# Attention stage of a decoder-layer kernel: convolution taps dealt out by the length of the query block, the sample convolution three steps later, the sample queries copied ahead of the first exponentials

## Chip, core and metric

One core of a Trainium2 chip runs the whole kernel. The metric is the device time of one execution in microseconds (us), the median over the runs shown.

## What is computed

One inference step of a decoder layer for 1024 prompt tokens and 8 x 4 sample tokens (1056 rows, stored with channels on the partitions): a half-step feed-forward block, one joint input projection that feeds latent attention (8 heads) and a depthwise convolution (512 channels, width 31), an output projection over both, a second half-step feed-forward block and a gated embedding. The change touches the part between the two projections:

```python
# prompt attention, blocks of 128 queries, causal, one softmax for each head and block
s = (einsum('bthn,bshn->bhts', q_nope[:, q0:q1], k_nope[:, :q1])
     + einsum('bthp,bsp->bhts', q_pe[:, q0:q1], kpe[:, :q1])) * SCALE
pr = softmax(where(causal, s, NEG_INF))
out = einsum('bhts,bshv->bthv', pr, v[:, :q1])

# sample attention: 4 queries of each of 8 sequences over 2048 cached latents and 4 new ones
s = (einsum('bthr,bsr->bhts', q_abs, ckv_all) + einsum('bthp,bsp->bhts', q_pe, kpe_all)) * SCALE
o = einsum('bthr,rhv->bthv', einsum('bhts,bsr->bthr', softmax(mask(s)), ckv_all), w_uv)

# convolution: 31 taps for each channel, for the prompt rows and for the sample rows
v = u[..., :512] * sigmoid(u[..., 512:])
c = depthwise_conv(concat([history, v]), conv_w) + conv_b
c = silu(layernorm(c, g_cn, b_cn))
```

Inputs and outputs are 32-bit floats.

## The kernel before

Every engine has its own program and its own in-order queue; semaphores join them, and the order of the work is written out by hand. In the trace, PE is TensorE, DVE is VectorE, ACT is ScalarE, POOL is GpSimd and SP is SyncE.

**Steps.** The heads are taken in four pairs p = 0 to 3, the queries in eight blocks i = 0 to 7 of 128. A step s = 8p + i (0 to 31, `STEPS`) is one block of one pair; each of its two heads (`hh`) has (i + 1) x 128 keys. So a step with a low i is short, one with a high i long. The work is staggered: in step s the engines make the scores of step s + 1 and finish the values of step s - 1. Below, (s, hh) names a head's part of a step, and "scores (9, 0)" is what step 9, first head, needs.

**TensorE in step s** (`attention`, line 998): scores (s + 1, 0), the transposes of (s, 0) (line 912), scores (s + 1, 1) (line 898), a sample operation, the values of step s - 1 (line 923), the transposes of (s, 1), perhaps a second sample operation. Scores of a head may be written only when the exponential of the same head of the step before has read the bank. In the last step of a pair (i = 7) there are no next scores; TensorE makes the next pair's keys, queries and values instead (`uk_tile`, `nope_tile`, `uv_tile`, lines 816 and 831), and between them scores (s + 1, 0) and (s + 1, 1).

**VectorE in step s** (loop that starts behind line 2428): `peak` (s + 1, 0), the row maximum, read from PSUM (line 2360); one tap; `scale_first`, which waits for the exponential (s + 1, 0), takes the reciprocal of its row sum (line 2366) and scales that head's probabilities (line 2373); `peak` (s + 1, 1); one tap; `inverse` (s + 1, 1), which waits for the second exponential; in steps 0 to 3 `sample_products` (line 2342); `low_av` of s - 1 (line 2379), which waits for ScalarE's `high_av`; the step's first sample operations; in steps 0 to 3 `sample_sums` (lines 2351 and 2353); what is left of the step's taps; the step's second sample operations. In the last step of a pair the taps lie between two `low_av`; then come `peak` of both heads of the next pair, `scale_first`, `inverse`, and `TAPS_HEAD` taps.

**Taps.** One tap is one multiply-add over 128 x 1024 elements (line 2301; the first of a channel group is line 2304). There are 4 x 31 = 124; 24 are made before this stage, 100 in it. `TAPS_AT[s]` is the number in step s.

**ScalarE in step s**: exponential (s + 1, 0) (line 1502), the copies of the transposes (line 1513), exponential (s + 1, 1), `high_av` (line 1528), first sample operations, the second head's copies, `scale_second` (s + 1) (line 1522), second sample operations. Ahead of the loop stand the exponentials of step 0, its `scale_second`, and eight copies of the sample queries (line 1592).

**Sample operations.** `SLOT_PLACES` deals them out, ten for each pair. In pairs 0 and 2: eight S (scores against 256 cached latents, line 954; ScalarE copies them out, line 1542, and VectorE takes their maximum, line 2388), then N in the second slot of i = 6 (scores against the new latents; VectorE adds a mask and makes the overall maximum, lines 2390 to 2394, `ss_max`), then the first T. N on ScalarE waits for `ss_max` and then makes the first sample exponential (line 1533). In pairs 1 and 3: V (values, line 986) with T (transposes, line 971), then U, W (i = 6, second slot; VectorE scales the result, line 2401) and O (i = 7). Each S and V reads cached latents that SP and POOL load (lines 465 and 467) into one of two buffers; load n starts when operation n - 2 is done.

Of the kernel before, what the change touches and what calls it, by code (L numbers as in the profile page):

```python
# [20 lines left out]
CC = CONV_CH // P  # L21
# [139 lines left out]
def block_of(s):  # L161
    return divmod(s, QB)


def proj_count(p, n):

    return Z_PRO + Z_PAIR * (p - 1) + n
# [27 lines left out]
    T_ORDER += [op for op in _second if op[0] in "TU"]  # L195
C_ORDER = [("S", g, c) if k == 0 else ("V", g, c) for g in range(2) for k in range(2) for c in range(TILES)]
GLU_TAPS = (0, 0, 0, 3, 4, 2, 0, 4, 4, 2, 2, 3)
TAPS_AT = 3 * (2, 2, 2, 2, 2, 2, 2, 10) + (2, 2, 3, 3, 3, 3, 0, 0)
TAPS_HEAD = 4


class Tally:
# [14 lines left out]
def program(nc, wstream, ffw, pairw, wpe_d, wn_d, ukT_d, xT, hist, gains, trig, ident_d, tri_d, smask_d, cache,  # L217
# [936 lines left out]
    def _(act):  # L1154
# [342 lines left out]
        def exponentials(s, hh):  # L1497

            p, i = block_of(s)
            w, u = (i + 1) * P, 2 * s + hh  # L1500
            act.wait_ge(s_max, u + 1)
            nc.scalar.activation(pr[:, s % 2, hh, 0:w], psf[:, 1024 * hh:1024 * hh + w], ACT.Exp,  # L1502
                                 bias=stat[:, 4 + u % 4:5 + u % 4], accum_out=stat[:, 8 + u % 4:9 + u % 4])\
                .then_inc(s_exp, 1)
# [11 lines left out]
        def scale_second(s):  # L1516

            p, i = block_of(s)
            w = (i + 1) * P
            u = 2 * s + 1  # L1520
            act.wait_ge(s_recip, s + 1)
            nc.scalar.activation(pr[:, s % 2, 1, 0:w], pr[:, s % 2, 1, 0:w], ACT.Copy,
                                 scale=stat[:, 12 + u % 4:13 + u % 4]).then_inc(p_norm[1], 1)
# [60 lines left out]
        def wo_high(o):  # L1584
            high(N_WO + o, (N_WO + o) % RING)

        exponentials(0, 0)
        exponentials(0, 1)
        scale_second(0)
        act.wait_ge(rope_done, GROUPS4)  # L1590
        for hd in range(HEADS):
            last = nc.scalar.activation(qabs[NOPE:K96, 2, :, DEC_T * hd:DEC_T * (hd + 1)],
                                        qpe[ROPE * (hd % 4):ROPE * (hd % 4 + 1), hd // 4, SEQ:ROWS]
                                        .rearrange("p (b t) -> p b t", b=DEC_B), ACT.Copy)
        last.then_inc(qabs_done, 1)
        for s in range(STEPS):
            p, i = block_of(s)
            ends = i == QB - 1
            slots = SLOTS_AT[s]
            if not ends:  # L1600
                exponentials(s + 1, 0)
            transposed_out(s, 0)
            if not ends:
                exponentials(s + 1, 1)
            if i:
                high_av(s - 1)
            for op in slots[0]:
                sample_step(*op)
            transposed_out(s, 1)
            if s == STEPS - 1:  # L1610
                wo_high(0)
                wo_high(1)
            if not ends:
                scale_second(s + 1)
            for op in slots[1]:
                sample_step(*op)
            if ends and p < PAIRS - 1:
                k_out(proj_count(p + 1, 0), 1, 0)
                q_out(proj_count(p + 1, 1), 0, 0)
                q_out(proj_count(p + 1, 2), 2, 1)  # L1620
                q_out(proj_count(p + 1, 3), 3, 2)
            if ends:
                high_av(s)
            if ends and p < PAIRS - 1:
                exponentials(s + 1, 0)
                exponentials(s + 1, 1)
                v_out(proj_count(p + 1, 4), 1, 0)
                scale_second(s + 1)
                v_out(proj_count(p + 1, 5), 3, 1)
                k_out(proj_count(p + 1, 6), 1, 1)  # L1630
# [145 lines left out]
    def _(ve):  # L1776
# [642 lines left out]

        ve.wait_ge(hist_in, 16 * CC)  # L2420
        ve.wait_ge(pair_ready, T_FF2)
        convolve(1)
        peak(0, 0)
        peak(0, 1)
        scale_first(0)
        inverse(0, 1).then_inc(s_recip, 1)
        convolve(1)
        moved(2)
        for s in range(STEPS):
            p, i = block_of(s)  # L2430
            ends = i == QB - 1
            slots = SLOTS_AT[s]
            more = TAPS_AT[s]
            if not ends:
                peak(s + 1, 0)
                convolve(1)
                scale_first(s + 1)
                peak(s + 1, 1)
                convolve(1)
                inverse(s + 1, 1).then_inc(s_recip, 1)  # L2440
                more -= 2
            if s < CC:
                sample_products(s)
            if i:
                low_av(s - 1)
            for op in slots[0]:
                sample_step(*op)
            if s < CC:
                sample_sums(s)
            convolve(max(more, 0))  # L2450
            if s == STEPS - 2:
                channel_sums()
            if s == STEPS - 1:
                centre(0)
            for op in slots[1]:
                sample_step(*op)
            if s == STEPS - 1:
                centre(1)
                centre(2)
            if ends:  # L2460
                low_av(s)
            if ends and p < PAIRS - 1:
                peak(s + 1, 0)
                peak(s + 1, 1)
                scale_first(s + 1)
                inverse(s + 1, 1).then_inc(s_recip, 1)
                convolve(TAPS_HEAD)
        ve.wait_ge(av_hi, STEPS + 1)
# [296 lines left out]
```

## Time and profile before

| | us |
|---|---|
| time, median of 3 runs | 2184.48 |
| lowest and highest of them | 2182.82, 2185.47 |
| time of the profiled execution | 2184.74 |
| its span, first to last instruction | 2182.9 |
| the attention stage in it | 949 to 1206 |

The span is 1.84 us short of the profiled execution's time, which is 0.26 us above the median. The profile gives for each engine its busy time, for each stretch the busy time of every engine and the clock that TensorE was granted, and for each instruction its start, its duration and, in square brackets, how long its engine stood idle before it and what ended that. A line of the timeline with xN is N like instructions run together; its duration is that of all.

### The profile page before, as it was taken

How to read it: one execution, taken by the hardware profiler on the slowest of the kernel's cores; microseconds unless marked ns; L12 is line 12 of the kernel's file. 1: busy time of each engine (PE TensorE's matmuls, PEld its weight loads, DVE VectorE, ACT ScalarE, POOL GpSimd, SP SyncE). 2: the span in 40 equal slices, each digit the busy share in tenths (PEclk: the TensorE clock that was granted, in tenths of full speed). 3: DMA queues.
4: the chain of work that ended last, by engine and by line, in shares of the span. 5: the costliest groups of instructions: out<-in, count | busy, mean ns of one | idle time of the engine just before them, and what ended most of it. 6: DMA issues, size and time to landing. Idle time of an engine off the chain costs nothing.

```text
span 2182.9 us, 38171 instructions
## 1 busy us (share of the span) xinstructions
PE 2108.1 (97%) x13636; PEld 1995.2 (91%) x13636; DVE 1546.2 (71%) x2478; ACT 805.1 (37%) x1437; POOL 96.3 (4%) x158
## 2 busy tenths in 40 slices
PE   7999999999999999988999899999999999999897
PEld 7999999999999899855655799999999999999896
DVE  8866666766766766668787747776676776676767
ACT  7333223233222324146565534333322223322625
POOL 0000000000000000022232100000000000000000
PEclk9999999999999999999999999999999999999998
DMA  4121111122111232047454401111111111111202
GB/s 143 39 58 58 38 38 58 39 57 58 39 47 50 93 111 88 23 140 125 137 170 130 153 25 34 54 44 58 53 38 44 53 43 58 58 38 58 78 30 80
DMA packets 81847, 149.32 MB, mean 68 GB/s; under 512 B 14306, under 2 KB 36259, under 8 KB 81507
## 3 DMA queue, kind: packets, MB, share of 16 engines
q1 hardware_dynamic: 72338, 121.14, 18.7%
q0 software_dynamic: 8192, 25.54, 4.3%
q10 hardware_dynamic: 1232, 1.54, 0.2%
q8 instruction: 51, 0.84, 0.2%
q14 instruction: 34, 0.27, 0.0%
HBM read 137.76 MB, written 10.42 MB: 68 GB/s over the span
## 4 chain that ended last, share of the span: by engine, by line
PE 82%; DVE 11%; ACT 3%; DMA 1%; issue 1%; POOLq 0%; POOL 0%; ACTq 0%; DVEq 0%; SPq 0%
PE ps L635 26%; PE ps L636 26%; PE ps L637 26%; DVE cacc L2301 3%; DVE stat L2360 1%; PE ps L816 1%; PE ps L898 1%; ACT pr L1502 1%; DMA h<-in_xT 1%; DVE rstd L1798 1%; DVE h L1955 1%; PE ps L912 1%; DVE wlo L1781 1%; DVE pr L2373 1%; DMA raw<-in_wstream 0%
## 5 line engine op out<-in xcount | busy, mean ns | idle before, releaser
L635 PE MATMUL ps<-n_hi,blo 128*128 128x352 f32 x1312 | 425.0, 324 | 8.2 <-DVE n_lo L2101 7.6
L637 PE MATMUL ps<-n_hi,bhi 128*128 128x352 f32 x1312 | 421.4, 321 | 0.0
L636 PE MATMUL ps<-n_lo,bhi 128*128 128x352 f32 x1312 | 421.3, 321 | 0.0
L635 PE MATMUL ps<-H,blo 128*128 128x352 f32 x1056 | 341.9, 324 | 4.7 <-DVE h L1955 3.4
L636 PE MATMUL ps<-L,bhi 128*128 128x352 f32 x1056 | 339.0, 321 | 0.0
L637 PE MATMUL ps<-H,bhi 128*128 128x352 f32 x1056 | 338.7, 321 | 0.0
L1947 DVE SCALAR_TENSOR_TENSOR h<-ps,h 128x352 f32<-128x352 f32 x480 | 243.4, 521 | 99.1 <-PE ps L637 94.8
L1210 ACT ACTIVATE bhi<-raw 128x512 fp32r<-128x512 f32 x264 | 164.8, 626 | 317.4 <-PE ps L637 315.2
L635 PEld LDWEIGHTS ps<-n_hi,blo 128*128 128x128 f32 x1312 | 246.7, 188 | 9.5 <-issue 8.0
L635 PE MATMUL ps<-n_hi,wlo 128*128 128x352 f32 x720 | 239.5, 333 | 16.1 <-issue 7.1
L636 PEld LDWEIGHTS ps<-n_lo,bhi 128*128 128x128 f32 x1312 | 247.4, 189 | 0.2
L637 PEld LDWEIGHTS ps<-n_hi,bhi 128*128 128x128 f32 x1312 | 246.6, 188 | 0.0
L1868 DVE TENSOR_TENSOR blo<-raw,bhi 128x512 fp32r<-128x512 f32 x264 | 177.8, 687 | 94.2 <-ACT bhi L1210 90.5
L637 PE MATMUL ps<-n_hi,whi 128*128 128x352 f32 x720 | 233.7, 325 | 0.0
L636 PE MATMUL ps<-n_lo,whi 128*128 128x352 f32 x720 | 233.1, 324 | 0.0
L1216 ACT ACTIVATE bhi<-bsum 128x512 fp32r<-128x512 f32 x120 | 75.1, 632 | 417.9 <-DVE bsum L1895 197.3
L635 PE MATMUL ps<-xh_T,blo 128*128 128x352 f32 x640 | 206.4, 323 | 0.0
L636 PE MATMUL ps<-xl_T,bhi 128*128 128x352 f32 x640 | 205.2, 321 | 0.0
L637 PE MATMUL ps<-xh_T,bhi 128*128 128x352 f32 x640 | 204.9, 320 | 0.0
L635 PEld LDWEIGHTS ps<-H,blo 128*128 128x128 f32 x1056 | 198.6, 188 | 6.2 <-DVE h L1955 4.3
L636 PEld LDWEIGHTS ps<-L,bhi 128*128 128x128 f32 x1056 | 198.8, 188 | 0.1
L637 PEld LDWEIGHTS ps<-H,bhi 128*128 128x128 f32 x1056 | 198.3, 188 | 0.0
(231 smaller groups left out, 3281.6 us busy)
## 6 DMA issues: line engine op xcount, KB each, us to landing
raw<-in_ffw SPq DMA_DIRECT2D x264, 256.0 KB, 2.7
raw<-in_wstream SPq DMA_DIRECT2D x35, 512.0 KB, 3.7
tT<-in_cacheT SPq DMA_DIRECT2D x64, 144.0 KB, 3.2
tT<-in_cacheT POOLq DMA_DIRECT2D x64, 144.0 KB, 3.3
tN<-in_cache SPq DMA_DIRECT2D x64, 128.0 KB, 2.8
tN<-in_cache POOLq DMA_DIRECT2D x64, 128.0 KB, 3.1
hsave<-h POOLq DMA_DIRECT2D x3, 1408.0 KB, 6.3
h<-hsave SPq DMA_DIRECT2D x3, 1408.0 KB, 13.0
```

What stands on the lines that cost most here:

```text
L635: nc.tensor.matmul(out, w_l, x_h, start=first, stop=False, skip_group_check=onto)
L636: nc.tensor.matmul(out, w_h, x_l, start=False, stop=False, skip_group_check=onto)
L637: return nc.tensor.matmul(out, w_h, x_h, start=False, stop=last, skip_group_check=onto)
L816: last = nc.tensor.matmul(out, w[:, col + c * width:col + (c + 1) * width], rhs(c), start=(c == 0), stop=(c == chunks - 1))
L898: nc.tensor.matmul(psf[:, hh * 1024 + c:hh * 1024 + e], q[:, hh, i * P:(i + 1) * P], k[:, hh, c:e], start=True, stop=(e < w))
L912: last = nc.tensor.transpose(ps[:, 4 + n % 2, (j - c) * P:(j - c + 1) * P], pr[:, s % 2, hh, j * P:(j + 1) * P], ident[:, :])
L1210: nc.scalar.activation(bhi[(a.slot + k) % BLKS][:, :], half_raw[x], ACT.Copy).then_inc(blk_hi, 1)
L1216: nc.scalar.activation(bhi[w][:, :], s4[:, :] if k == 6 else bsum[w][:, :], ACT.Copy).then_inc(blk_hi, 1)
L1502: nc.scalar.activation(pr[:, s % 2, hh, 0:w], psf[:, 1024 * hh:1024 * hh + w], ACT.Exp, bias=stat[:, 4 + u % 4:5 + u % 4], accum_out=stat[ ...
L1868: nc.vector.tensor_tensor(blo[w][:, :], src, bhi[w][:, :].bitcast(f32), ALU.subtract).then_inc(blk_ready, 1)
L1947: nc.vector.scalar_tensor_tensor(out=h[:, o, rows(r)], in0=bank(4 + y % 4), scalar=0.5, in1=h[:, o, rows(r)], op0=ALU.mult, op1=ALU.add).t ...
L2301: last = nc.vector.scalar_tensor_tensor(out=out, in0=src, scalar=w, in1=written[c][1], op0=ALU.mult, op1=ALU.add)
```

## The change

The table of taps has few in short steps and many in long ones (sum over a pair's steps: 20, 27, 27 and 15, where the table of before has 24, 24, 24 and 16 and the list of taps is empty two short of that), three taps at the head of pairs 1 to 3 where it was four, and before step 0 both taps stand behind `inverse` (0, 1), where one stood ahead of `peak` (0, 0). A step with no tap takes both row maxima first; a step with one has none in front of `inverse`. The sample convolution's four channel groups go from steps 0 to 3 to steps 3 to 6. On ScalarE the eight copies of the sample queries stand ahead of the first exponentials.

```diff
-TAPS_AT = 3 * (2, 2, 2, 2, 2, 2, 2, 10) + (2, 2, 3, 3, 3, 3, 0, 0)
-TAPS_HEAD = 4
+TAPS_AT = (0, 1, 1, 1, 1, 2, 2, 12) + 2 * (0, 1, 2, 2, 3, 4, 5, 10) + (0, 1, 2, 3, 4, 4, 1, 0)
+TAPS_HEAD = 3
@@ ScalarE
-        exponentials(0, 0)
-        exponentials(0, 1)
-        scale_second(0)
         act.wait_ge(rope_done, GROUPS4)
         for hd in range(HEADS):
             last = nc.scalar.activation(qabs[NOPE:K96, 2, :, DEC_T * hd:DEC_T * (hd + 1)],
                                         qpe[ROPE * (hd % 4):ROPE * (hd % 4 + 1), hd // 4, SEQ:ROWS]
                                         .rearrange("p (b t) -> p b t", b=DEC_B), ACT.Copy)
         last.then_inc(qabs_done, 1)
+        exponentials(0, 0)
+        exponentials(0, 1)
+        scale_second(0)
@@ VectorE
         ve.wait_ge(pair_ready, T_FF2)
-        convolve(1)
         peak(0, 0)
         peak(0, 1)
         scale_first(0)
         inverse(0, 1).then_inc(s_recip, 1)
-        convolve(1)
+        convolve(2)
         moved(2)
@@ in each step
                 peak(s + 1, 0)
-                convolve(1)
-                scale_first(s + 1)
-                peak(s + 1, 1)
-                convolve(1)
+                if more:
+                    convolve(1)
+                    scale_first(s + 1)
+                    peak(s + 1, 1)
+                else:
+                    peak(s + 1, 1)
+                    scale_first(s + 1)
+                if more > 1:
+                    convolve(1)
                 inverse(s + 1, 1).then_inc(s_recip, 1)
                 more -= 2
-            if s < CC:
-                sample_products(s)
+            if 3 <= s < 3 + CC:
+                sample_products(s - 3)
             if i:
                 low_av(s - 1)
             for op in slots[0]:
                 sample_step(*op)
-            if s < CC:
-                sample_sums(s)
+            if 3 <= s < 3 + CC:
+                sample_sums(s - 3)
             convolve(max(more, 0))
```

## Rows read from the trace of the kernel before

**Rows 1.** Page: busy time, share of the span and instructions of each engine.

```profile
PE 2108.1 (97%) x13636; PEld 1995.2 (91%) x13636; DVE 1546.2 (71%) x2478; ACT 805.1 (37%) x1437; POOL 96.3 (4%) x158
```

**Rows 2.** Busy time by stretch: the stage, then steps 0, 5, 9, 13, 25.

```profile
core 0: us, PE busy (x) PEld busy (x) DVE busy (x) ACT busy (x) POOL busy (x), PEclk, DMA share, GB/s
949.00:1206.00 257.00, 233.95 (x1999) 144.90 (x2000) 215.31 (x335) 155.28 (x383) 74.36 (x130) 0.97 0.59 153
...
953.22:959.85 6.63, 5.46 (x32) 2.80 (x33) 6.49 (x13) 3.28 (x13) 1.30 (x3) 0.54 0.34 103
...
987.51:997.10 9.59, 9.33 (x92) 5.47 (x93) 6.54 (x11) 6.68 (x15) 2.34 (x5) 1.00 0.49 134
...
1029.79:1033.89 4.10, 3.98 (x32) 1.76 (x31) 4.06 (x10) 2.73 (x8) 1.49 (x3) 1.00 0.63 188
...
1054.75:1062.78 8.03, 7.71 (x62) 4.52 (x61) 5.72 (x8) 5.23 (x11) 3.94 (x7) 1.00 0.77 239
...
1159.22:1166.12 6.90, 6.90 (x34) 3.14 (x34) 4.25 (x11) 3.93 (x12) 2.02 (x4) 0.55 0.49 139
```

**Rows 3.** Groups of VectorE's instructions in the stage: xcount, busy and mean ns.

```profile
L2301 DVE SCALAR_TENSOR_TENSOR cacc<-vext,gain,cacc 128x1024 f32<-128x1024 f32 x96 | 120.2, 1284 | 0.0
...
L2351 DVE TENSOR_REDUCE cacc<-windows 128x32 f32<-128x992 f32 x4 | 4.7, 1186 | 0.1
L2342 DVE TENSOR_TENSOR windows<-vs,gain 128x992 f32<-128x992 f32 x4 | 4.7, 1172 | 0.0
```

**Rows 4.** Timeline of ScalarE, start of the stage: start, us, instruction, xcount.

```profile
949.56 1.28 ACT L1502 ACT_TABLE_LOAD   x1
...
952.36 1.89 ACT L1592 ACTIVATE qabs<-qpe 32x32 f32<-32x32 f32 x8
```

**Rows 5.** Timeline of TensorE, steps 0 to 2: first scores, first S, last transposes.

```profile
951.46 0.67 PE L898 MATMUL ps<-k,q 96*128 96x256 f32 x2 [2.53 <-ACT pr L1502]
...
954.39 2.79 PE L954 MATMUL ps<-tT,qabs 96*32 96x256 f32 x24 [1.60 <-ACT qabs L1592]
...
967.17 0.55 PE L912 MATMUL ps<-ident,pr 128*128 128x128 f32 x3
```

**Rows 6.** Timeline of VectorE: row maximum in step 3, and two bare waits.

```profile
974.24 0.82 DVE L2360 TENSOR_REDUCE stat<-ps 128x1 f32<-128x640 f32 x1
...
1150.39 0.16 DVE L2366 RECIPROCAL stat<-stat 128x1 f32<-128x1 f32 x1 [0.33 <-ACT pr L1502]
...
1200.15 0.16 DVE L2366 RECIPROCAL stat<-stat 128x1 f32<-128x1 f32 x1 [1.27 <-ACT pr L1502]
```

**Rows 7.** Timeline of VectorE, last step of pair 0: a wait, then ten taps.

```profile
1007.79 0.29 DVE L2379 TENSOR_TENSOR n_lo<-ps,n_hi 128x128 fp32r<-128x128 f32 x1 [2.59 <-ACT n_hi L1528]
1008.00 12.04 DVE L2301 SCALAR_TENSOR_TENSOR cacc<-vext,gain,cacc 128x1024 f32<-128x1024 f32 x10
```

**Rows 8.** Timeline of TensorE, step 8: transposes that wait for ScalarE's copies.

```profile
1027.54 0.30 PE L912 MATMUL ps<-ident,pr 128*128 128x128 f32 x1 [1.03 <-ACT PT L1513]
```

**Rows 9.** Timeline of TensorE, pair 2: sample operations S1 and S3.

```profile
1096.55 1.50 PE L954 MATMUL ps<-tT,qabs 96*32 96x256 f32 x24
...
1106.92 1.50 PE L954 MATMUL ps<-tT,qabs 96*32 96x256 f32 x24 [0.53 <-DMA tT<-in_cacheT]
```

**Rows 10.** Timeline of VectorE (W of step 14) and TensorE (O of step 15).

```profile
1071.24 0.48 DVE L2401 TENSOR_SCALAR olat<-ps,stat 128x256 f32<-128x256 f32 x1
...
1074.35 0.38 PE L978 MATMUL ps<-ident,olat 128*128 128x128 f32 x2
```

**Rows 11.** Timeline of VectorE, then ScalarE: N in step 22.

```profile
1134.59 0.16 DVE L2394 TENSOR_REDUCE stat<-stat 128x1 f32<-128x9 f32 x1
...
1134.17 1.18 ACT L1522 ACTIVATE pr<-pr,stat 128x1024 f32<-128x1024 f32 x1
1135.21 0.75 ACT L1533 ACTIVATE SS<-SS,stat 128x512 f32<-128x512 f32 x1
```

**Rows 12.** Timeline of TensorE, step 23: transposes of the second head.

```profile
1136.75 1.09 PE L912 MATMUL ps<-ident,pr 128*128 128x128 f32 x8
```

## Prediction

> **What bounds the kernel now.** I read the page first: TensorE is busy for 97% of the span, so elsewhere a gain on another engine is worth nothing [rows 1]. Then the busy time by stretch, for the stage that the change touches: of its 257.0 us TensorE works 234.0 and VectorE 215.3 [rows 2]. So TensorE stands still for 23 us, and that is the ceiling of anything a better order can bring. The same view step by step says who is late. In step 9 VectorE works 4.06 of 4.10 us: a short step is VectorE's. In step 13 TensorE works 7.71 of 8.03 and VectorE only 5.72: a long step is TensorE's, and has room for about two taps. In step 0 and step 25 the granted clock is 0.54 and 0.55 of 2.4 GHz, so TensorE ran most of them at 1.2 GHz; step 25 took 6.90 us, where step 9, which is as long, took 4.10 [rows 2]. Last come the timelines, for what each wait ends on.
>
> The change moves VectorE's work from short steps to long ones. Nothing of it is removed: 100 taps at 1.28 us (1.20 in a row: ten take 12.04) and four groups of the sample convolution at 1.19 + 1.17 = 2.4 us stay [rows 3, 7]. Everything hangs on where they stand against a wait.
>
> **The change part by part.** I carry one number along: how much later (+) or earlier (-) than before the stage runs.
>
> *Start.* The eight copies take 1.89 us and now precede the load of the exponential's table, so the first exponential comes 1.89 later [rows 4]. TensorE waited 2.53 us for it already, and now waits 4.4; against that, S0 no longer waits its 1.60 for the copies [rows 5]. On VectorE one tap moves from a place where it had to wait anyway to behind `inverse` (0, 1), 1.2 us. The maximum (1, 0) comes at **+3.1**. `moved`, behind these taps, lets ScalarE write S0 out, which needs it only after the second exponential of step 1: no cost. No DMA is issued by a moved instruction, and SP's and POOL's queues stay as they are.
>
> *Steps 0 to 2.* Three sample groups go (-7.2), two taps stand for six (-4.8). But a tap between the second maximum and `inverse` was cover: VectorE now waits for that exponential. The nearest rows give 0.33 us for 128 columns and 1.27 for 1024 [rows 6]; I take 0.8, three times, +2.4 (ends +1.0 and +3.8). VectorE would stand at -6.5. TensorE can't follow: from S0 on it has no gap to speak of until the transposes that end at 967.72 [rows 5], half of that at 1.2 GHz. Scores (4, 0) follow them, 1.2 us long, so their maximum comes at 968.9 for 974.24 [rows 6]: **-5.3**.
>
> *Steps 3 to 6.* Three more groups than before (+7.2), six taps for eight (-2.4), two bare waits of about 1.1 (+2.2), and the 3.0 us that VectorE stood idle in step 5 (9.59 less 6.54 [rows 2]) are filled: **-1.3**. VectorE is the late engine here, so what was won at the start is mostly paid back.
>
> *Step 7 and the head of pair 1.* Ten taps lie between the two `low_av`, and ScalarE stands at the next exponential until they are done. Twelve are +2.4, three taps for four at the head -1.2: **-0.1** at the maximum (9, 0). The 2.59 that `low_av` waited [rows 7] stays: its end is ScalarE's queue behind N, which moves with VectorE.
>
> *Pair 1.* With no tap in step 8 the two waits of 1.03 us on ScalarE's copies there nearly go (one has its row [rows 8]; there are two of that length here and two in step 24): -1.8. From step 9 on TensorE has 0.3 us to give for each step, and the loads stand next: S3 began 8.9 us after S1 had ended, 0.53 of that waiting for the data [rows 9], and an operation of every kind is bound to that spacing. I take **-2.3** by step 14. There three taps stand ahead of W, 3.6 us; W was done at 1071.72, O needs it at 1074.35 [rows 10], so 2.6 of them are covered: **-1.5**. The head's tap: **-2.7** on VectorE.
>
> *Pair 2.* TensorE starts it at -1.5, VectorE at -2.7; the short steps give up to 1.5, the spacing of the loads takes about 1: **-2.2** at step 22. Its five taps leave three ahead of N, 3.6 us. ScalarE waits for N's maximum before the sample exponential, and behind that stand its copies of the transposes, which TensorE needs. Before, N ended at 1134.75 while ScalarE was busy until 1135.35 [rows 11], so 0.6 of the 3.6 is covered and 3.0 is paid: **+0.8** at the transposes of 1136.75 [rows 12]. The ends of this price are 0 (if ScalarE is itself later than I think) and 3.6. The head's tap: **-0.4**.
>
> *Pair 3.* The two waits at its start go (-1.8) and with them, I think, the clock's fall: step 25 is 6.9 us for the 4.1 of step 9, of which I count 2.5. The loads take 1.3. **-3.4** at its end. The tap in step 30 lies where VectorE waits 1.2 for an exponential; nothing.
>
> Sum -3.4: from a span of 2182.9 to 2179.5, and 1.84 around it make 2181.3 against 2184.74 profiled. The median lies 0.26 lower: **2181.0 us**.
>
> **The clock, row and rule.** TensorE stood still for 2.53 and 1.60 us with 1.2 us of work between, and the clock was low thereafter; in step 24 two gaps of 1.0 us did the same, in step 8 the same two gaps did not [rows 2, 5, 8]. In the sum I therefore leave it where it was at the start and take it away in pair 3. The Trainium skill, page "TensorE: Matmul & The Clock Gate", Part 1, says that "the default state is throttled, and activity releases the throttle". The trace agrees in steps 0 and 25; step 8 shows that a gap alone doesn't decide. By that rule a new standstill costs twice, itself and the slow work behind it: two of the rivals.
>
> **The rivals.**
> *The taps ahead of N cost nothing* (0.15). ScalarE is late for N anyhow, and the gains of the pairs add up: -3.4 - 3.0 = -6.4, 2178.0. For it: 23 us of standstill on TensorE [rows 2]. Against it: the rows of N, 0.6 us apart [rows 11].
> *The short steps give nothing* (0.10). If loads and TensorE set steps 8 to 13 and 16 to 21 whatever VectorE does, the ends are paid all the same: pair 0 stays at -0.1, pair 1 adds 1.0 (W's uncovered part) - 1.2, pair 2 adds 3.0 - 1.2, pair 3 gives the clock's 2.5 less 1.3: about +0.3, 2184.8. For it: the spacing of the loads [rows 9]. Against it: VectorE without idle time in step 9 [rows 2].
> *The clock falls at the ends* (0.20). With N late by 3, TensorE stands some 4 us in step 23, and as long in step 7, where N moves with a late VectorE: longer than any gap that the rows show. The projections behind, 9 us of work, would run at 1.2 GHz for the 6 us that it lasted in step 0 [rows 2], 3 us longer, of which the taps cover half: +1.5 at each of two ends, -0.4 in all, 2184.0.
> *The clock falls at the heads too* (0.10), the slower one. In the head TensorE's last projection waits for ScalarE, and ScalarE for the maxima behind the ten or twelve taps. If TensorE is there 2 us earlier than before it stands 2 us longer, and steps 8 and 9, 16 and 17 and still 25 run at 1.2 GHz, 2.5 us each: -3.4 + 3.0 + 2.5 x 3 = +7.1, 2191.5. For it: step 25, with two gaps of 1 us. Against it: step 8, with the same. It decides from three of these five places on.
> *The change doesn't do what it says* is no rival: all moved work is in the trace by line.
>
> **How the numbers follow.** The forecast has 0.45. Its own range is 2178 to 2184, from the ends of the bare waits (1.4 each way), of N, and of the clock's 2.5. The whole range takes in the first three rivals and half of the way to the last: 2176 to 2188. A measurement of this kernel tells 0.2%, 4.4 us, from no change. Below 2180.1: the first rival and a third of the forecast, 0.30. Above 2188.9: the last rival, 0.10. Between: 0.60.
>
> **What would show it.** Right: the first exponential 1.9 us later; the maximum of step 3 about 5 earlier and that of step 8 level; in step 22 a wait of ScalarE on N of about 3 us, and TensorE's wait behind it; a full clock in steps 24 and 25. Wrong: step 7 more than 3 us earlier (then the sample convolution found cover), no wait on N, or a clock below 0.9 in step 7, 9 or 23.

## Result, and the profile after

| | us |
|---|---|
| before, median of 6 runs | 2184.43 |
| changed, median of 6 runs | 2192.61 (2189.99 to 2194.75) |
| changed against before | 1.0032, 95% interval 1.0022 to 1.0043 |
| profiled execution after: time, span | 2194.48, 2192.7 |

The changed kernel is about 7 us slower by the ratio (the medians lie 8.2 apart); 2181.0 was forecast, within 2176 to 2188. Both profiled executions begin the stage at the same time (row maxima at 948.90 and 948.74), and the changed one ends it 9 us later: the loss is made there.

Busy time by stretch of the changed kernel (columns as in [rows 2]): the stage, then places where the clock was low.

```profile
949.00:1215.00 266.00, 237.27 (x1999) 147.63 (x2000) 219.30 (x336) 155.10 (x384) 74.53 (x130) 0.96 0.58 148
964.00:972.00 8.00, 5.86 (x46) 3.81 (x46) 3.45 (x8) 3.33 (x9) 3.22 (x7) 0.79 0.94 259
1024.00:1032.00 8.00, 7.02 (x36) 3.61 (x37) 5.66 (x12) 4.93 (x17) 0.01 (x1) 0.79 0.00 0
1044.00:1052.00 8.00, 6.16 (x45) 3.92 (x46) 3.54 (x8) 3.65 (x9) 2.48 (x5) 0.79 0.64 194
1104.00:1112.00 8.00, 5.45 (x41) 3.06 (x40) 4.41 (x9) 3.37 (x9) 3.11 (x6) 0.79 0.79 214
1148.00:1152.00 4.00, 3.83 (x7) 1.77 (x8) 4.00 (x4) 1.58 (x5) 0.00 (x0) 0.57 0.00 0
1172.00:1180.00 8.00, 6.38 (x39) 3.24 (x38) 5.14 (x10) 4.71 (x16) 3.25 (x7) 0.79 0.74 213
```

Against [rows 2] TensorE works 237.3 us for 234.0 and stands still for 28.7 (266.0 less 237.3) where it stood 23.0. So the 9 us are 5.7 us more standstill and 3.3 us more time for the same work. The second part is the granted clock: before, it was low only in steps 0 and 1 (0.54 and 0.95) and in step 25; now at the start and at six places more, step 25 not among them. What stands ahead of each is in TensorE's timeline of the changed kernel:

```profile
966.14 1.50 PE L954 MATMUL ps<-tT,qabs 96*32 96x256 f32 x24 [2.14 <-DMA tT<-in_cacheT]
...
1024.98 3.21 PE L816 MATMUL ps<-ckv,pw 128*128 128x512 f32 x4 [1.99 <-ACT V L1449]
...
1045.84 1.77 PE L986 MATMUL ps<-tN,PT 128*32 128x256 f32 x16 [2.06 <-issue]
...
1106.94 2.29 PE L954 MATMUL ps<-tT,qabs 96*32 96x256 f32 x24 [2.55 <-DMA tT<-in_cacheT]
...
1146.86 1.07 PE L912 MATMUL ps<-ident,pr 128*128 128x128 f32 x8 [3.16 <-ACT PT L1513]
...
1175.54 1.76 PE L986 MATMUL ps<-tN,PT 128*32 128x256 f32 x16 [0.80 <-DMA tN<-in_cache]
```

S2 of pair 0, V3 of pair 1, S2 of pair 2 and V2 of pair 3 stand for cached latents that have not landed (at V3 the profile names no releaser; that it was the load as well is what the runs below bear out). S3 of [rows 9] waited 0.53. At 1024.98 and 1146.86 it is the end of a pair. Behind all six work runs at 1.2 GHz: S2 of pair 2 takes 2.29 us for the 1.50 of [rows 9], and the projections at 1024.98 take 3.21 us for the 1.98 that they take in the kernel of the table alone, one of the experiments below. TensorE's timeline of that kernel:

```profile
1024.54 1.98 PE L816 MATMUL ps<-ckv,pw 128*128 128x512 f32 x4 [2.25 <-ACT V L1449]
```

VectorE's timeline at the end of pair 0 of the changed kernel:

```profile
1002.23 1.78 DVE L2342 TENSOR_TENSOR windows<-vs,gain 128x992 f32<-128x992 f32 x1
...
1004.58 1.19 DVE L2351 TENSOR_REDUCE cacc<-windows 128x32 f32<-128x992 f32 x1
...
1006.39 0.16 DVE L2394 TENSOR_REDUCE stat<-stat 128x1 f32<-128x9 f32 x1
1008.57 0.29 DVE L2379 TENSOR_TENSOR n_lo<-ps,n_hi 128x128 fp32r<-128x128 f32 x1 [2.02 <-ACT n_hi L1528]
1008.77 14.43 DVE L2301 SCALAR_TENSOR_TENSOR cacc<-vext,gain,cacc 128x1024 f32<-128x1024 f32 x12
```

Its ScalarE's timeline at N of pair 2:

```profile
1141.05 1.18 ACT L1522 ACTIVATE pr<-pr,stat 128x1024 f32<-128x1024 f32 x1
1145.41 0.72 ACT L1533 ACTIVATE SS<-SS,stat 128x512 f32<-128x512 f32 x1 [3.18 <-DVE stat L2394]
```

The last sample group stands ahead of N in step 6 (2.97 us in its two large rows), and ScalarE waits 2.12 us for that N (1006.58), where it did not wait before. The twelve taps take 14.43 us for the 12.04 of [rows 7]. In step 22 ScalarE waits 3.18 us for N, where it came straight through in [rows 11].

Last, why loads are late: GpSimd's timeline in the changed kernel when pair 2 begins. Each row is one DMA of 144 KB.

```profile
1099.58 0.52 POOL L465 DMA_DIRECT2D tT<-in_cacheT  x1 [22.25 <-issue]
1100.75 0.51 POOL L465 DMA_DIRECT2D tT<-in_cacheT  x1 [0.64 <-issue]
1101.90 0.51 POOL L465 DMA_DIRECT2D tT<-in_cacheT  x1 [0.64 <-issue]
1103.05 0.51 POOL L465 DMA_DIRECT2D tT<-in_cacheT  x1 [0.64 <-issue]
1104.20 0.51 POOL L465 DMA_DIRECT2D tT<-in_cacheT  x1 [0.64 <-issue]
```

A load is four such DMAs on each of two queues, 1.15 us apart because a page number is read into a register ahead of each; the next load follows without a gap. From its first issue (1099.58) to the work that it releases (1106.94) a load takes 7.36 us: 3.98 for the issues, 3.38 for the last to land. It can start only when the operation two before has left its buffer. So two short steps together can't be much shorter than a load. The kernel before had the same stream; GpSimd's timeline, first and last issue of the load for S3 of pair 2:

```profile
1099.29 0.51 POOL L465 DMA_DIRECT2D tT<-in_cacheT  x1 [1.18 <-issue]
...
1102.76 0.74 POOL L465 DMA_DIRECT2D tT<-in_cacheT  x1 [0.64 <-PE ps L954]
```

S1 had left the buffer at 1098.05, and S3 began at 1106.92 [rows 9]: 7.63 us behind the first issue. TensorE's waits for loads at S and V sum to 2.4 us over the stage of the kernel before and to 8.0 in the changed one.

### The profile page after: what moved, and what is told of

Read it like the earlier page. It is cut to its first block, busy times and chain, and to the rows that moved or that the text cites. A ratio compares the mean times of both kernels' runs of the same rounds, so it can differ in the third digit from the quotient of the medians.

```text
span 2192.7 us, 38171 instructions
## 1 busy us (share of the span) xinstructions
PE 2113.4 (96%) x13636; PEld 2000.4 (91%) x13636; DVE 1548.9 (71%) x2478; ACT 805.2 (37%) x1437; POOL 96.5 (4%) x158
## 4 chain that ended last, share of the span: by engine, by line
PE 83%; DVE 10%; ACT 3%; DMA 2%; issue 1%; SPq 0%; POOLq 0%; ACTq 0%; POOL 0%; DVEq 0%
PE ps L635 26%; PE ps L636 26%; PE ps L637 26%; DVE cacc L2301 3%; PE ps L816 2%; DVE stat L2360 1%; PE ps L898 1%; ACT pr L1502 1%; DVE h L1955 1%; DVE rstd L1798 1%; DMA h<-in_xT 1%; DVE wlo L1781 1%; PE ps L954 1%; PE ps L923 0%; DVE pr L2373 0%
## 5 line engine op out<-in xcount | busy, mean ns | idle before, releaser
L636 PE MATMUL ps<-n_lo,whi 128*128 128x352 f32 x720 | 234.0, 325 | 0.0
```

Source lines behind the costliest of these rows:

```text
L636: nc.tensor.matmul(out, w_h, x_l, start=False, stop=False, skip_group_check=onto)
```

## Experiments

Two theories. **Loads:** the short steps got shorter than the load stream allows, TensorE stands for a load and then runs at 1.2 GHz. **Ends:** the loss is what was put ahead of N and W and into step 7. All ratios are to the kernel before, timed on the same chip beside the run; medians of different rows are not compared, because the kernel before itself had medians from 2184.4 to 2189.0 beside them.

| kernel | median us | ratio to before | 95% interval |
|---|---|---|---|
| changed | 2192.61 | 1.0032 | 1.0022 to 1.0043 |
| start alone | 2188.98 | 1.0013 | 1.0004 to 1.0021 |
| sample convolution alone | 2186.93 | 1.0012 | 1.0001 to 1.0023 |
| table alone | 2188.06 | 1.0008 | 0.9998 to 1.0017 |
| changed, N and W ahead of their taps | 2188.90 | 1.0012 | 1.0000 to 1.0024 |
| changed, light loads | 2185.60 | 1.0004 | 0.9992 to 1.0017 |
| before, light loads | 2190.39 | 1.0023 | 1.0014 to 1.0032 |
| changed, early page numbers | 2184.39 | 0.9993 | 0.9981 to 1.0004 |
| before, early page numbers | 2185.37 | 0.9993 | 0.9984 to 1.0001 |
| changed, filled waits | 2188.39 | 1.0010 | 1.0001 to 1.0018 |
| changed, early numbers, N and W first | 2181.97 | 0.9968 | 0.9955 to 0.9980 |
| combination | 2179.50 | 0.9967 | 0.9955 to 0.9979 |
| combination, late page numbers | 2180.17 | 0.9965 | 0.9953 to 0.9977 |

To see where a kernel loses or wins, the next table has one number for each step, from VectorE's timeline: how much later (+) or earlier (-) than in the kernel before the row maximum (k, 0) is made, each counted from that kernel's maximum (0, 0). A rise from one k to the next is a loss made between them. Each column is one execution, and executions of one kernel differ by several us: the sample convolution's and the combination's are the fastest of their kernel's, that of early numbers with N first is the slowest. So a column tells where time went in that execution, and the ratio what the kernel costs.

| k | changed | start | sample | table | N, W first | light loads | early numbers | filled | early, N first | combin. | combin., late numbers |
|---|---|---|---|---|---|---|---|---|---|---|---|
| 1 | 3.3 | 3.3 | 0.0 | 0.0 | 3.3 | 3.3 | 3.3 | 3.3 | 3.3 | 0.0 | 0.0 |
| 4 | -2.6 | 3.2 | -5.4 | -0.9 | -2.7 | -3.2 | -5.5 | -2.4 | -3.9 | -0.9 | -0.9 |
| 7 | -0.7 | 3.2 | -1.6 | -1.1 | -0.7 | -1.2 | -1.2 | -0.5 | 1.3 | -1.1 | -1.0 |
| 8 | 3.3 | 3.1 | 0.0 | 1.6 | 3.3 | 2.8 | 3.7 | 3.5 | 5.3 | 0.1 | -1.0 |
| 10 | 2.3 | 3.1 | 0.0 | -0.8 | 2.3 | 1.8 | 2.7 | 1.1 | 3.0 | -2.2 | -3.4 |
| 14 | 5.6 | 2.3 | -1.0 | -0.9 | 5.4 | 0.9 | 1.8 | 1.4 | 2.1 | -3.1 | -3.2 |
| 19 | 2.7 | 3.9 | -1.0 | -3.8 | 3.4 | -2.1 | -1.1 | -1.5 | 0.1 | -5.1 | -5.2 |
| 21 | 7.0 | 4.7 | -1.4 | 0.5 | 9.2 | -2.0 | -0.6 | 1.5 | 1.1 | -4.6 | -2.8 |
| 23 | 7.1 | 4.7 | -1.4 | 0.7 | 9.4 | -1.8 | -0.4 | 1.6 | 1.2 | -4.4 | -2.6 |
| 24 | 10.4 | 4.8 | -1.3 | 3.9 | 10.3 | 0.9 | 3.0 | 4.8 | 2.7 | -3.0 | -1.7 |
| 31 | 9.2 | 5.0 | -2.6 | 0.5 | 5.6 | -3.1 | -2.0 | 1.6 | -2.4 | -8.0 | -6.4 |

**The parts, one at a time.** Each is the kernel before with one part of the change's diff.

Start alone (the eight copies first, both taps behind `inverse`):

> Kernel before with the start alone: the eight query copies ahead of the first exponentials, both taps behind the inverse of step 0. Theory L (the loss comes where TensorE stands for a cached-latent load and then runs at 1.2 GHz): no short step gets shorter, so no new load wait; VectorE begins about 3 us later and the sample convolution still fills steps 0 to 3, so the stage ends 0 to 3 us later, 2184.5 to 2187.5. Theory E (the loss comes at the ends, from taps ahead of N and twelve taps in step 7): nothing of that is here, within 1 us of before at the end of pair 0 and after, 2183.5 to 2185.5.

Sample convolution alone (steps 3 to 6):

> Kernel before with the sample convolution alone moved from steps 0 to 3 to steps 3 to 6. Theory L: steps 0 to 2 lose 2.4 us each on VectorE, TensorE meets the load of S2 before it has landed (a wait of 1 to 2 us) and runs on at 1.2 GHz for some 8 us; steps 3 to 6 carry the groups; the end of pair 0 is 1 to 3 us later and the rest of the stage as before: 2185.5 to 2187.5. Theory E: steps 0 to 2 gain and steps 3 to 6 give it back, N of pair 0 in step 6 has the same two taps: 2184 +- 1, without a new wait on a load.

Table alone (taps, head, order of the maxima):

> Kernel before with the tap table alone (and the three head taps and the order of the maxima that go with it). Theory L: in pairs 1 to 3 the waits on loads of S2, V2 and V3 appear with half clock behind them, 1.5 to 3 us each, and make up most of the loss: +5 to +8, 2189.5 to 2192.5, with over half of it at places that are not ends. Theory E: the loss is the 3 us at N of pair 2, about 2 at W of pair 1 and 2 to 3 at step 7: +6 to +8 as well, but the offset against before jumps at steps 7, 14 and 22 and stays level in between.

The start costs 3.3 us at once, and no later step gives them all back (+2.8 by its ratio, interval 0.9 to 4.6): alone it is a loss, as theory loads had it and theory ends had not. The sample convolution alone is 5.4 us ahead at k = 4, which is what the prediction had for the whole change. There S3 waits for its load, and the clock falls (0.72 from 972 to 976):

```profile
972.01 1.50 PE L954 MATMUL ps<-tT,qabs 96*32 96x256 f32 x24 [1.87 <-DMA tT<-in_cacheT]
```

(TensorE's timeline of that kernel.) The wait is one operation later than expected, and theory ends had none. By k = 6 only 1.3 of the lead are left. The wait is not the only reason: two of the moved groups, 2.4 us each, stand between k = 4 and 6 too, and this run doesn't part the two. The rest goes at N of step 6, for which ScalarE now waits behind the last group. ScalarE's timeline of that kernel:

```profile
1005.51 0.72 ACT L1533 ACTIVATE SS<-SS,stat 128x512 f32<-128x512 f32 x1 [2.12 <-DVE stat L2394]
```

At k = 8 the offset is 0.0, as theory ends had it; theory loads had +1 to +3. The ratio says 2.6 us slower (interval 0.2 to 5.0), but the profiled execution ends the stage at -2.6, so where that time goes isn't shown.

The table alone loses 2.7 us between k = 7 and 8 (twelve taps), 4.3 between 19 and 21 (S2), 3.2 between 23 and 24 (N), and wins 2.4 to 4 at each head (8 to 10, 16 to 19, 24 to 27). Its expected jumps at steps 7 and 22 are there, the one at 14 is not, and over half of the loss is not at a load: both theories hold a part. By its ratio it is 1.8 us slower, not the 5 to 8 that both expected: with the start and the sample convolution of before it meets one load wait of 2.5 us, two of 0.5 and 1.0, and none above 0.5 in pairs 1 and 3.

**N and W first.** In steps i = 6 of the changed kernel:

```diff
-            convolve(max(more, 0))
+            if i != 6:
+                convolve(max(more, 0))
...
             for op in slots[1]:
                 sample_step(*op)
+            if i == 6:
+                convolve(max(more, 0))
```

> Changed kernel, with the taps that are left in a pair's step of i = 6 put behind N or W instead of ahead of them (three taps in step 22, two in step 14, none in step 6 beyond the two in front). Theory E: N of pair 2 comes 3 to 4 us earlier, TensorE's wait in step 23 falls from 3.2 us to under 1 and its clock stays full there, W of pair 1 likewise: 5 to 7 us better than the changed kernel, 2185.5 to 2187.5. Theory L: only the 3 to 4 us of step 22 are won, and part of that is given back behind the ten taps that now begin later: 2188.5 to 2190.5.

TensorE's timeline of that kernel in step 23, where it waited 3.16 us:

```profile
1142.68 1.07 PE L912 MATMUL ps<-ident,pr 128*128 128x128 f32 x8 [0.18 <-ACT PT L1513]
...
1146.97 1.88 PE L816 MATMUL ps<-ckv,pw 128*128 128x512 f32 x4
```

Between k = 23 and 24 it loses 0.9 instead of 3.2, and the projections take 1.88 us where the changed kernel had 3.58: the clock stays. The waits at S2 and V3 are as in the changed kernel (2.46 and 1.89). The ratios differ by 0.0020, 4.4 us with an interval of some 3.5 each way; both theories' sizes lie in it. In the traces N gives 2.3 of it; another 2 come from V2 of pair 3, whose wait fell from 0.80 to 0.29 us without a fall of the clock, and that is no end.

**Light loads.** Loads with c of 2 and more bring one page by each queue for four; TensorE's waits count accordingly. So three quarters of these latents are left out, and the sample part is computed from what lies in the buffers:

```diff
-        for j in range(4):
+        for j in range(4 if c < 2 else 1):
```

> Changed kernel, but the six loads of a pair behind its first two bring one page by each of two queues where they brought four (the sample part is computed from what lies in the buffers). Theory L: the waits for S2, V2, V3 of up to 2.6 us go and the half clock behind them, about 8 us of waits and as much again of slow clock, of which VectorE gives back half: 5 to 9 us better than the changed kernel, and level with or better than the kernel before with the same loads. Theory E: the time moves by under 2 us, and the changed kernel stays 6 to 8 us behind the kernel before with the same loads.

> Kernel before, with the same light loads: six of a pair's eight bring one page by each queue where they brought four. Theory L: the kernel before waits for few loads (0.53 us at S3 of pair 2), so it gains 0 to 2 us, 2182.5 to 2184.5; the difference of the changed kernel with light loads to this one is -3 to +3 us. Theory E: 0 to 1 us gained, and a difference of +6 to +8.

The waits for loads are gone, and so are the jumps of the changed kernel between k = 10 and 14 and between 19 and 21. It ends the stage 3.1 us ahead of the kernel before, where it was 9.2 behind. By the ratios it is 4 us faster than the kernel before with the same loads (1.0004 to 1.0023), instead of 7 slower. That is near what theory loads expected and far from the +6 to +8 of theory ends. In the traces, though, the kernel before with light loads ends its stage at -2.5 as well, so that only 0.6 us are the change's. (Behind the issue of the last output both kernels with light loads take 8.3 and 8.4 us to the span's end, the kernel before 3.7. It is in both, outside the stage, and its cause is open; for it the kernel before is slower with light loads though its stage is shorter.) Busy time of the changed kernel with light loads in steps 18 to 20:

```profile
1098.00:1108.00 10.00, 10.00 (x97) 5.72 (x98) 9.19 (x19) 6.89 (x19) 1.03 (x2) 1.00 0.21 62
```

TensorE works 10.00 of 10.00 us. So in this stretch, short steps behind a head, there was nothing left to win: with no load in the way, TensorE is the floor. From k = 10 to 14 this kernel wins 0.9, and the kernel before with light loads wins as much there (1.0); from 19 to 23 it wins nothing.

**Early page numbers.** The four reads stand ahead of the wait for the buffer, so that only DMAs stand behind it:

```diff
+        pages = []
+        for j in range(4):
+            at = (4 * g + j) * N_PAGES + PPT * c + pg
+            pages.append(eng.value_load(ptab[0:1, at:at + 1], ...))
         if n >= 2:
             ... eng.wait_ge(...)
-        for j in range(4):
-            at = (4 * g + j) * N_PAGES + PPT * c + pg
-            page = eng.value_load(ptab[0:1, at:at + 1], ...)
+        for j, page in enumerate(pages):
```

> Changed kernel, with the four page numbers of each load read into registers ahead of the wait for its buffer, so that behind the wait only the four DMAs are issued. Theory L, issue: a load is late because its four issues stand 1.15 us apart behind the wait (4.6 us); with the reads ahead they stand closer, the load lands 1 to 2 us earlier, the waits of 2.1 to 2.6 us at S2 and V3 fall under 1 and three or four of the falls of the clock go: 4 to 8 us better than the changed kernel, 2184.5 to 2188.5. Theory L, bytes: a load is 1.15 MB by both queues, 4.6 us at the 250 GB/s that the steps show, and the transfer itself is the limit: under 1 us better, 2191.5 to 2193. Theory E: no change, 2192 to 2193.

> Kernel before, with the page numbers read ahead of the wait in the same way. All theories: the kernel before waits 0.53 us for one load and next to nothing for others, so the gain is 0 to 1.5 us, 2183 to 2184.5. If it gains 3 or more, loads set its short steps too, without a wait that the trace names.

GpSimd's timeline of the changed kernel with early page numbers:

```profile
1095.28 2.30 POOL L467 DMA_DIRECT2D tT<-in_cacheT  x4 [21.73 <-PE ps L956]
1099.85 2.44 POOL L467 DMA_DIRECT2D tT<-in_cacheT  x4 [2.28 <-issue]
```

and TensorE's, S2 of pair 2:

```profile
1101.04 1.50 PE L956 MATMUL ps<-tT,qabs 96*32 96x256 f32 x24 [0.39 <-DMA tT<-in_cacheT]
```

(Lines are two further down in this kernel: L467 and L956 are L465 and L954.) Four issues take 2.30 us instead of 3.98, a load 5.76 (1095.28 to 1101.04) instead of 7.36, and the wait is 0.39 instead of 2.55. The queue itself is no faster: it still needs 4.57 us from one load's first issue to the next one's (1095.28 to 1099.85). What got shorter is the time from a free buffer to the landed load. Bytes were not the limit: 1096 to 1104 moves 281 GB/s here, 1104 to 1112 of the changed kernel 214. This reordering alone, with no work left out, takes the whole loss back: from 1.0032 to 0.9993, 8.5 us (uncertain by some 3.4). The prediction's -5.3 at the maximum of step 3 is now there (-5.5 at k = 4), and the stage ends at -2.0 (the kernel before with the same edit: -0.9). In the kernel before the same edit brings 0.0007, within its uncertainty; with it, the change is worth nothing either way (0.9993 both).

In the traces one DMA takes 0.5 us of issue and 3.4 to land, a row of four with a read ahead of each 3.98 before the last is issued and 3.38 after. The Trainium skill, page "DMA: Bandwidth & Descriptors", section "Anatomy of one DMA — SWDGE (gpsimd) path", has "the fixed cost is dominated by completion latency, not setup latency". For one DMA the trace agrees so far as the issue is the small part; the 3.4 us hold the transfer too, which the rows don't part from the completion. For the row of four, the issues with the reads are the larger half.

**Filled waits.** Transposes of the identity that nobody reads, 14 and 16, on TensorE ahead of its wait for S2 in pairs 0 and 2:

```diff
+FILL = {("S", 0, 2): 14, ("S", 1, 2): 16}
...
                 load = C_ORDER.index((op, g, c))
+                for _ in range(FILL.get((op, g, c), 0)):
+                    at = 0 if op == "S" else TOK
+                    nc.tensor.transpose(ps[:, 7, at:at + P], ident[:, :], ident[:, :])
```

> Changed kernel, with 14 and 16 transposes of the identity that nobody reads put on TensorE ahead of its waits for the loads of S2 in pair 0 and in pair 2 (about 2 us of work each at 0.14 us, for waits of 2.14 and 2.55 us). Theory clock: the standstill is what drops the granted clock, and the half clock behind it costs 1 to 2 us beside the wait; with TensorE busy the clock stays at 1.00 behind both places and 2 to 3.5 us are won: 2189 to 2190.5. Rival: behind the wait other engines are as late as TensorE, the half clock costs nothing of its own: within 1 us of the changed kernel, or up to 2 worse where the transposes hold back what follows.

TensorE's timeline of that kernel at S2 of pair 2, then the busy time behind it:

```profile
1100.08 1.92 PE L950 MATMUL ps<-ident 128*128 128x128 f32 x16
1103.02 1.50 PE L958 MATMUL ps<-tT,qabs 96*32 96x256 f32 x24 [1.03 <-DMA tT<-in_cacheT]
```

```profile
1100.00:1108.00 8.00, 6.97 (x66) 4.95 (x65) 5.49 (x10) 3.86 (x10) 3.19 (x6) 1.00 0.82 229
```

It is 4.8 us better than the changed kernel (difference of the ratios, uncertain by some 3), more than either theory had. Not all of that is the clock: the shifted steps no longer met V3's wait (0.79 us at that place for 2.06). S2 of pair 2 can be compared by itself, with two other kernels beside it. TensorE's timeline and busy time of the table alone:

```profile
1101.74 2.77 PE L954 MATMUL ps<-tT,qabs 96*32 96x256 f32 x24 [2.52 <-DMA tT<-in_cacheT]
```

```profile
1100.00:1108.00 8.00, 6.26 (x46) 3.83 (x47) 4.13 (x10) 2.49 (x8) 2.69 (x5) 0.79 0.69 197
```

and of the combination with late page numbers:

```profile
1100.37 1.50 PE L954 MATMUL ps<-tT,qabs 96*32 96x256 f32 x24 [2.03 <-DMA tT<-in_cacheT]
```

```profile
1098.00:1106.00 8.00, 5.81 (x55) 3.48 (x57) 6.25 (x11) 4.53 (x12) 3.73 (x7) 1.00 0.87 251
```

| S2 of pair 2 | standstill or fill, us | clock behind it | k = 19 to 21 |
|---|---|---|---|
| changed | 2.55 | 0.79 | +4.3 |
| table alone | 2.52 | 0.79 | +4.3 |
| filled | 1.92 + 1.03 | 1.00 | +3.0 |
| combination, late numbers | 2.03 | 1.00 | +2.5 |

With a full clock the steps lose the standstill (the fill counted in it) and no more than 0.5; where the clock fell they lose 1.8 us beside it. The bare wait of 2.03 us did not drop the clock, those of 2.5 did; so the fill may have helped by shortening the wait as well as by its work.

**Combinations.** The start and sample convolution of before, the table with (0, 1, 1, 1, 2, 3, 2, 10) in pair 0, N and W first, early page numbers; the same with late page numbers; and the changed kernel with early numbers and N and W first.

> Kernel before with the start and the sample convolution as they were, the tap table of the changed kernel except for pair 0 (0, 1, 1, 1, 2, 3, 2, 10 instead of 0, 1, 1, 1, 1, 2, 2, 12), the rest of the taps of each step of i = 6 behind N and W, and the page numbers of loads read ahead of the wait. If the losses are those seen in the table alone (3.2 us at N of pair 2, 4.1 at the load of S2 in pair 2, 2.7 in step 7) and the gains at the heads of pairs stay (2.4 each): 4 to 8 us better than the kernel before, 2177 to 2181. If what is won at the heads is given back elsewhere: 2183 to 2186.

> The last combination (2179.5 us) with the page numbers read behind the wait again, as in both kernels: start and sample convolution of before, tap table without the twelve, N and W ahead of the rest of the taps. If the load stream sets a floor under short steps whatever VectorE does: the wait of 2.5 us for S2 of pair 2 and the half clock behind it come back, some 4 us, 2183 to 2185, level with the kernel before. If the early page numbers had no part in its gain: 2179 to 2181.

> Changed kernel, with the page numbers of loads read ahead of the wait and the rest of the taps of i = 6 behind N and W. If the two losses are separate, the 3.4 us that the kernel with early page numbers still loses between steps 23 and 24 go as well, less up to 1 that comes back at the next head: 2 to 3.5 us better than it, 2181 to 2182.5, and the offset does not jump between steps 23 and 24. If N only hides another late engine: level with it, 2184 to 2185.

The combination is 7 us faster than the kernel before, and so faster than both, and it came out at the 2177 to 2181 that were expected; its stage ends 8.0 us earlier. Busy time of that stage:

```profile
949.00:1198.00 249.00, 230.53 (x2000) 143.48 (x2001) 217.71 (x335) 154.19 (x384) 73.44 (x130) 0.99 0.61 158
```

TensorE works 230.5 us and stands for 18.5 (23.0 before).

Without the early numbers it is as fast: I had expected some 4 us back. The wait at S2 did come back (2.03 us, above), but no other above 1 us, and the clock didn't fall. So the loads are not a fixed price of this table. The changed kernel with both repairs is 0.0025 better than the one with early numbers (5.5 us, uncertain by some 3.7; 2 to 3.5 were expected), and the jump at N is 1.5 instead of 3.4. With them the changed kernel is as fast as the combination (0.9968 and 0.9967), though it has the start and the sample convolution that alone cost 2.8 and 2.6 us: their price, too, depends on what stands around them.

## Why the prediction was wrong

From -3.4 to +9.2 at the stage's end are 12.6 us. By the prediction's own steps:

- **Start, +3.1.** Measured +3.12 (953.22 to 956.34). Right, to the tenth.
- **Steps 0 to 2, -5.3 at the maximum of step 3.** Measured -2.6 (-2.75 on the trace's clock). The bare waits that the step added were right (0.74 to 1.06 us for 0.8 to 1.1), and so was the floor by TensorE's transposes: with early numbers it is -5.5. What failed is that no load stood in this step's sum: S2 waited 2.14 us and ran into half clock. By the end of the pair that no longer counts: with early numbers the maximum (8, 0) is at +3.7 all the same.
- **Steps 3 to 6, and step 7.** +1.1 at the maximum (8, 0) by the sum (-1.3 and two taps), +3.3 measured; 2.2 of the 12.6, for all of pair 0. Two taps more in step 7 cost 2.4, as priced. But "three more groups" were put into steps 3 to 6 as a sum, without asking what stands behind the last: it is N of step 6. I priced what is put ahead of N in step 22 and not, by the same rule, in step 6. The sample convolution alone shows it: +1.6 between k = 7 and 8 without a tap moved, and the wait of 2.12 us on N.
- **Pair 1: -1.8 at the head, -2.3 by step 14.** 5.7 of the 12.6. The head's waits did go: -2.4 from k = 8 to 10 in the table alone. In the changed kernel it was -1.0, because TensorE entered step 8 at 1.2 GHz. Then V2 and V3 waited 0.41 and 2.06 us and the clock fell again: +3.4. Behind the head the sum still had a gain of 0.4 (-1.9 to -2.3), bounded by the loads' spacing [rows 9]: the term was mis-sized, and had the wrong sign.
- **W, +0.8.** Measured 0.0. Covered. (The sum slipped here: 3.6 less the 2.6 covered is 1.0, as the rivals have it.)
- **Pair 2, -2.2 at step 22.** 1.4 of the 12.6, W included. The steps from the head to k = 19 won 2.9, where 1.2 for the head's tap and up to 1.5 for short steps were put down; the loads, put at "about 1", took 4.3 at S2 alone. (How -2.2 follows from these figures isn't written: -1.5 less 1.5 and plus 1 is -2.0.)
- **N, +3.0.** Measured +3.2, by the path described: ScalarE's wait of 3.18, TensorE's of 3.16. Right; N first takes 2.3 of it away.
- **Pair 3, -4.2.** Measured -1.1; 3.1 of the 12.6. Steps 24 and 25 kept their clock, as forecast, and won 3.8 (k = 24 to 27). V2's wait of 0.80 us and half clock behind it in the next step took 2.6 back; 1.3 was put down for loads.

So the failed term is the loads: "about 1" in pair 2, 1.3 in pair 3, only a smaller gain in pair 1. In the changed kernel they cost 3.4 us in pair 1 (V2 and V3), 4.3 in pair 2 and 2.6 in pair 3, the slow clock behind them included. Pair 0 is the second step that failed, and there it is N of step 6, which had no price. With the loads out of the way the same change ends the stage at -3.1 (light loads) or -2.0 (early numbers). That looks like the sum's -3.4, but the kernel before with the same edits ends it at -2.5 and -0.9. What the change brings by itself once the loads are out of the way stays open: about 1 us in the traces, 4 (light loads) or nothing (early numbers) by the ratios, each uncertain by some 3.

The row that could have shown the loads was cited: [rows 9] has a spacing of 8.9 us and a wait that is already 0.53. The step not taken was to look at the queue that issues the loads in the kernel before. Its rows have 1.15 us for each DMA with hardly a gap, and 7.63 us from the first issue for S3 to S3; so the spacing would have been known as a floor and not as a price of 1 us.

**The rivals.** "The short steps give nothing" came near for steps 10 to 13 and 19 to 22, even with light loads, but it gave waits for loads no price, and its end of pair 0 was too cheap. "The clock falls at the ends" came true in steps 7 to 8 and 23. "The clock falls at the heads too" gives 2191.5, 1.1 from the median, and its price of 2.5 for the slow clock at each place is not far above the 1.8 measured at one; but most of the places are others. Heads 16 and 24 kept their clock; four of the falls stood behind loads. So its number came near by a mechanism that is only half right, which is luck. The chance of 0.10 for slower was too small: that a new standstill costs twice, which the prediction drew from the Trainium skill, "TensorE: Matmul & The Clock Gate", Part 1, was applied to standstills of the heads and ends only, while each wait that a saving uncovers is one.

What stays open: what decides whether the clock falls behind a wait; how the 7 us divide among the parts, since the three parts alone add up to 0.0033 of the time only within intervals as wide as each part, and with both repairs the start and the sample convolution cost nothing that the ratios show; and how much each step loses in other executions than the profiled ones.

## What to carry to other kernels

Before moving work out of short steps, list for each of them every stream that must keep up, the queue that issues the loads among them: the time of a load from its first issue to its landing, over the steps between two uses of a buffer, is a floor that no wait shows until the steps reach it. Price what is put ahead of a narrow operation that a second engine waits for, at each place where the change does so, not only at the one looked at. And read what can be read ahead of a wait there: in this kernel four register reads moved in front of a semaphore took back all that the change had lost. Then compare with the kernel before under the same edit, or its own gain is taken for the change's.

## What the runs showed of the hardware

- GpSimd issues a DMA in 0.5 us; with the read of a page number ahead of each it is one every 1.15 us. SyncE's queue is nearly as slow: 8 in 7.84 us of the changed kernel (from 1098.93).
- A standstill's length alone doesn't decide whether TensorE's clock falls. At the head of pair 1 the changed kernel stood 1.99 us and the clock fell; the table alone stood 2.25 us at the same place and it stayed (1.00 from 1024 to 1032). The same kernel differs from execution to execution: of 35 of the kernel before on one chip, seven with a mean clock of 0.989 took 2183.4 us on average and three with 0.984 took 2189.1. So the spread of these measurements goes with the clock.
- Where the clock fell at S2 of pair 2, the steps lost 1.8 us beside the wait, for 0.5 at most where it stayed. With useless work in the wait it stayed at 1.00, in one execution; behind the bare wait of 2.03 us it did too.
